# A four-layer transformer: another order of VectorE's and ScalarE's work around the output projections and mixers

**Trace summary.** The page is one execution under the profiler, slowest core; times in us unless marked ns, Lnnn a source line. Parts: engine busy times, 40 slices in busy tenths (PEclk is TensorE's granted clock), DMA queues, the critical chain, the costliest instruction groups (busy, mean ns, idle before and its releaser), DMA issues.

```text
span 1263.3 us, 26315 instructions
## 1 busy us (share of the span) xinstructions
PE 1239.6 (98%) x10099; PEld 1181.9 (94%) x10099; DVE 870.0 (69%) x1690; ACT 684.0 (54%) x1329; POOL 127.2 (10%) x142
## 2 busy tenths in 40 slices
PE   7999999999999999999999999999999999999999
PEld 6888999999996789999998889999999889999998
DVE  5888677777766867777677867666565666766553
ACT  5666455545465646555446765555345765555432
POOL 0000300001300030000462003000120001100000
PEclk9999999999999999999999999999999999999999
DMA  7323355434542135554467334555454333555551
GB/s 315 134 101 115 120 173 189 171 131 171 199 152 92 68 103 198 185 181 148 169 221 263 102 133 167 189 180 199 181 186 153 117 130 115 191 176 191 196 175 64
DMA packets 31567, 203.46 MB, mean 161 GB/s; under 512 B 3616, under 2 KB 4640, under 8 KB 10864
## 3 DMA queue, kind: packets, MB, share of 16 engines
q1 hardware_dynamic: 30096, 197.83, 44.1%
q0 software_dynamic: 800, 3.21, 0.7%
q10 hardware_dynamic: 576, 1.11, 0.3%
HBM read 201.09 MB, written 1.05 MB: 160 GB/s over the span
## 4 chain that ended last, share of the span: by engine, by line
PE 83%; DVE 9%; ACT 5%; issue 2%; POOL 0%; DMA 0%; SPq 0%; ACTq 0%; DVEq 0%
PE ps L709 24%; PE ps L710 23%; PE ps L711 23%; DVE w_lo L1771 5%; ACT w_hi L1300 2%; PE ps L1110 1%; PE ps L1078 1%; PE ps L1095 1%; PE ps L802 1%; PE ps L1056 1%; PE ps L803 1%; PE ps L804 1%; DVE h L1833 1%; PE ps L923 1%; PE ps L927 1%
## 5 line engine op out<-in xcount | busy, mean ns | idle before, releaser
L1771 DVE TENSOR_TENSOR w_lo<-raw,w_hi 128x1024 fp32r<-128x1024 f32 (+2 forms) x394 | 465.6, 1214 | 133.4 <-ACT w_hi L1300 132.6
L1300 ACT ACTIVATE w_hi<-raw 128x1024 fp32r<-128x1024 f32 (+2 forms) x394 | 379.0, 1002 | 178.7 <-PE ps L711 174.8
L709 PE MATMUL ps<-x_hi,w_hi 128*128 128x256 f32 (+2 forms) x1384 | 400.3, 289 | 11.4 <-DVE w_lo L1771 10.6
L710 PE MATMUL ps<-x_lo,w_hi 128*128 128x256 f32 (+2 forms) x1384 | 393.3, 284 | 0.0
L711 PE MATMUL ps<-x_hi,w_lo 128*128 128x256 f32 (+2 forms) x1384 | 392.8, 284 | 0.0
L709 PEld LDWEIGHTS ps<-x_hi,w_hi 128*128 128x128 f32 x1384 | 261.7, 189 | 17.6 <-issue 12.5
L710 PEld LDWEIGHTS ps<-x_lo,w_hi 128*128 128x128 f32 x1384 | 261.5, 189 | 0.6
L711 PEld LDWEIGHTS ps<-x_hi,w_lo 128*128 128x128 f32 x1384 | 261.5, 189 | 0.0
L709 PE MATMUL ps<-X_x_hi,w_hi 128*128 128x256 f32 (+2 forms) x568 | 162.4, 286 | 1.9 <-DVE h L1833 1.3
L710 PE MATMUL ps<-X_x_lo,w_hi 128*128 128x256 f32 (+2 forms) x568 | 160.9, 283 | 0.0
L711 PE MATMUL ps<-X_x_hi,w_lo 128*128 128x256 f32 (+2 forms) x568 | 160.6, 283 | 0.0
(11 more groups left out here) (310 smaller groups left out, 1769.4 us busy)
## 6 DMA issues: line engine op xcount, KB each, us to landing
raw<-in_weights SPq DMA_DIRECT2D x160, 1024.0 KB, 4.8
raw<-in_weights SPq DMA_DIRECT2D x32, 704.0 KB, 4.1
raw<-in_weights SPq DMA_DIRECT2D x4, 832.0 KB, 4.5
E_bias<-in_even_bias POOLq DMA_DIRECT2D x4, 768.0 KB, 8.5
cst<-in_consts SPq DMA_DIRECT2D x1, 1144.0 KB, 6.6
h<-in_tokens ACTq DMA_DIRECT2D x4, 272.0 KB, 6.3
raw<-in_weights SPq DMA_DIRECT2D x2, 512.0 KB, 6.1
out<-h SPq DMA_DIRECT2D x8, 128.0 KB, 4.8
```

Source lines behind the costliest of these rows:

```text
L709: pe.matmul(target, hi, xs[0], start=start, stop=False)
L710: pe.matmul(target, hi, xs[1], start=False, stop=False)
L1300: act.activation(w_hi[:, to + a:to + b], raw[:, fr + a:fr + b], ACT.Copy).then_inc(hi_made, 1)
L1771: dve.tensor_tensor(w_lo[:, to + a:to + b], raw[:, fr + a:fr + b], w_hi[:, to + a:to + b].bitcast(F32), ALU.subtract).then_inc(lo_made, 1)
```

**Old kernel.**

| what | value |
|---|---|
| time, median of three runs | 1264.72 us (1264.2 to 1266.04) |
| time of the profiled execution | 1265.07 us, its span 1263.3 us |
| TensorE (PE) busy | 1239.6 us, 98% of the span |
| VectorE (DVE) busy | 870.0 us, 69% |
| ScalarE (ACT) busy | 684.0 us, 54% |
| weights split, low part (L1771) | 465.6 us on VectorE, 394 instructions, 1214 ns mean |
| weights split, high part (L1300) | 379.0 us on ScalarE, 394 instructions, 1002 ns mean |
| granted TensorE clock | full in all 40 slices |

**Reference program.**

```python
def reference(x, ...):
    x = first_block(x, ...)     # differential attention + conv FFN, latent attention + conv FFN
    return second_block(x, ...) # even mixer + squared-ReLU MLP, odd mixer + squared-ReLU MLP

def second_block(x, ...):
    for layer in range(DEPTH):
        h = rms_norm_2(x, g_mix[layer])
        if layer % 2 == 0:
            x = x + even_mixer(h, ...)   # ends with einsum("bse,ed->bsd", y, w_out)
        else:
            x = x + odd_mixer(h, ...)    # likewise
        h = rms_norm_2(x, g_mlp[layer])
        x = x + squared_relu_mlp(h, w_up[layer], w_down[layer])
    return x
```

**Patch.** In the output projections VectorE adds all of the residuals 0 to 3 before it makes the low parts of slot 3, and the low parts of the next layer's first two slots come between the later residuals and low parts of x. ScalarE begins the split of the next layer's first slot when TensorE has finished with slot 2 of the projection (a new semaphore, `slot_read`) instead of after block 4, and ahead of the high part of block 4. The Ln/Exp table is loaded after out0 and out1 instead of before. In the mixers VectorE's refills come one step later; in the even mixer the gain's sum and the transposes of the norm's factor move to a later place in TensorE's stream, and the copy of the latter to the end of the step on ScalarE.

```diff
--- before.py
+++ after.py
@@ -137,6 +137,7 @@
 SUB_AT = (9, 11, 13, 17, 19, 21, 25, 27)
 OUT_AT = (10, 12, 14, 18, 20, 22, 26, 28)
 PAIRS = 8
+OUTS = ("a_o", "b_o", "e_o", "f_o")
 
 
 class Part:
@@ -293,6 +294,7 @@
         bias_in = [sem(f"bias_in{i}") for i in range(4)]
 
         done = sem("done")
+        slot_read = sem("slot_read")
         summed = sem("summed")
         head_sq = sem("head_sq")
         scored = sem("scored")
@@ -812,15 +814,16 @@
                     mixed_part(st, 0, c)
                     mixed_part(st, 1, c)
                 norm_sum(n)
-                if a.name == "E":
-                    gain_sum()
                 for s in range(2, a.last + 1):
                     for c in range(KC):
                         mixed_part(st, s, c)
-                    if s == 2:
+                        if a.name == "E" and (s, c) == (2, 2):
+                            gain_sum()
+                        if a.name == "E" and (s, c) == (3, 2):
+                            turn_rstd(a)
+                    if s == 2 and a.name == "O":
                         turn_rstd(a)
-                        if a.name == "O":
-                            forget_gate()
+                        forget_gate()
                     if a.name == "O":
                         if s == 4:
                             forget_turn()
@@ -1000,7 +1003,9 @@
                 for half in range(2):
                     for b in range(4, 8):
                         for c in range(4 * half, 4 * half + 4):
-                            out_part(st, a, b, c)
+                            mm = out_part(st, a, b, c)
+                    if half == 0:
+                        mm.then_inc(slot_read, 1)
 
             def out_part(st, a, k, c):
                 operand, x_sem, x_at = src[st.name]
@@ -1025,6 +1030,7 @@
                 mm = passes(bank(bank_of(st, k), 0, st.n), s, slice(w0, w0 + P), operand(c, st.n), c == 0, c == KC - 1)
                 if c == KC - 1:
                     mm.then_inc(done, 1)
+                return mm
 
             def pair_steps(a, s):
                 for n in pair_at(SCORES_AT, a, s):
@@ -1387,11 +1393,8 @@
                             second_rstd()
                         else:
                             forget_weights()
-                    if s == 2:
-                        act.wait_ge(rcol_turned, a.rcol_turned + 1)
-                        act.activation(a.o["rcol"][:, 0:2].unsqueeze(2),
-                                       bank(2, 0, 32).rearrange("p (t c) -> p t c", t=2)[:, :, 0:1],
-                                       ACT.Copy).then_inc(rcol_made, 1)
+                    if s == 2 and a.name == "O":
+                        turned_rstd(a)
                     if a.name == "O":
                         forget_step(s)
                     for u in unit_summed(a, s):
@@ -1414,6 +1417,8 @@
 
                         for half in range(2):
                             whole(st.slot0 + st.slots + 2, half)
+                    if s == 2 and a.name == "E":
+                        turned_rstd(a)
                     if s <= a.last:
                         refill(st, s)
 
@@ -1423,13 +1428,13 @@
                 act.wait_ge(done, st.turn + 4)
                 for slot_at, half in ((n0 + 3, 0), (n0 + 3, 1)):
                     whole(slot_at, half)
+                name, = AFTER[st.name]
                 for k in range(8):
-                    for name in AFTER[st.name]:
-                        raw_hi(X[name], st, 0, k)
                     if k == 4:
-                        act.wait_ge(done, st.turn + 5)
+                        act.wait_ge(slot_read, 1 + OUTS.index(st.name))
                         for half in range(2):
                             whole(n0 + 4, half)
+                    raw_hi(X[name], st, 0, k)
                 act.wait_ge(done, st.turn + 8)
                 for half in range(2):
                     whole(n0 + 5, half)
@@ -1559,6 +1564,12 @@
                 if s == 6:
                     act.wait_ge(summed_up, 1)
                     act.activation(oO["c2"][:, :], bank(7, 0, SEQ), ACT.Copy, scale=-8.0).then_inc(gate_a, 1)
+
+            def turned_rstd(a):
+                act.wait_ge(rcol_turned, a.rcol_turned + 1)
+                act.activation(a.o["rcol"][:, 0:2].unsqueeze(2),
+                               bank(2, 0, 32).rearrange("p (t c) -> p t c", t=2)[:, :, 0:1],
+                               ACT.Copy).then_inc(rcol_made, 1)
 
             def head_square(a, u):
                 b, at = (u % 3) * SEQ, qk_block(a, u) * SEQ
@@ -1734,16 +1745,16 @@
             norm_rstd(N["ffn0"])
             act.preload_act_table(ACT.Silu)
             linear(ST["in0"])
+            linear(ST["out0"])
             act.preload_act_table_set("natural_log_exp_and_others")
-            linear(ST["out0"])
             latent_stage(ST["b_in"], atB, xB)
             out_stage(ST["b_o"])
             norm_rstd(N["ffn1"])
             act.preload_act_table(ACT.Silu)
             linear(ST["in1"])
-            act.preload_act_table_set("natural_log_exp_and_others")
             act.wait_ge(gains_made, 1)
             linear(ST["out1"])
+            act.preload_act_table_set("natural_log_exp_and_others")
             mixed_stage(ST["e_in"], atE, xE, N["final"])
             out_stage(ST["e_o"])
             linear(ST["up0"])
@@ -1925,29 +1936,31 @@
                         pair_lo(a, x, k)
                     for u in unit_summed(a, s):
                         head_scale(a, u)
-                    if s <= a.last:
-                        refill(st, s)
+
+                    if 2 <= s <= a.last + 1:
+                        refill(st, s - 1)
                     if s == a.last + 2:
                         for half in range(2):
                             whole(st.slot0 + st.slots + 2, half)
 
             def out_stage(st):
                 n0 = st.slot0
+                name, = AFTER[st.name]
                 for k in range(4):
                     residual(st, 0, 4, k)
-                    if k % 2:
-                        whole(n0 + 3, k // 2)
+                for half in range(2):
+                    whole(n0 + 3, half)
                 for k in range(4):
-                    for name in AFTER[st.name]:
-                        raw_lo(X[name], 0, k)
-                for k in range(4, 8):
+                    raw_lo(X[name], 0, k)
+                whole(n0 + 4, 0)
+                residual(st, 0, 4, 4)
+                whole(n0 + 4, 1)
+                for k in range(5, 8):
                     residual(st, 0, 4, k)
-                    for name in AFTER[st.name]:
-                        raw_lo(X[name], 0, k)
-                    if k in (4, 5):
-                        whole(n0 + 4, k - 4)
-                for half in range(2):
-                    whole(n0 + 5, half)
+                    raw_lo(X[name], 0, k - 1)
+                whole(n0 + 5, 0)
+                raw_lo(X[name], 0, 7)
+                whole(n0 + 5, 1)
 
             def whole(slot_at, half):
                 dve.wait_ge(hi_made, 2 * slot_at + half + 1)
```

**Predicted.** TensorE was taken to bound the kernel; 5 (projections) + 0.8 (tables) + 0.4 (gain sum) + 0.5 (mixers), less something for new waits, made about 6 us: 1258.7 us, range 1255.3 to 1262.8 us.

**After the run.** The edit saved 0.9% of the run time.

| kernel | median (us) | runs | ratio to before, 95% interval |
|---|---|---|---|
| before | 1264.95 (1264.2 to 1266.04) | 4 | |
| after | 1253.62 (1252.12 to 1254.98) | 4 | 0.991, 0.9892 to 0.9927 |

The change makes the kernel 11.3 us faster, about twice what was forecast. The page of the kernel after: its first part, the chain that ended last by engine, and the two groups of the weight split (idle time before them at the end).

What follows compares the result with a forecast made beforehand.

Steps and rivals of the forecast that it cites:

- TensorE bounds the kernel: Whole kernel: TensorE is the limit, idle for only 23.7 us of 1263.3 us.
- Its idle time is all that can be won: Whole kernel: reordering VectorE and ScalarE can give back gaps in TensorE's 23.7 us idle time and nothing else.
- The stops in the projections: Output projections: some 1.4 us of the third's 1.95 us of stops goes; four have alike gaps, so about 5 us.
- The earlier split: Third projection: split begun at its half and earlier refill bring the next layer's second slot about 1.5 us earlier; 0.9 us goes.
- The tables: Two table loads (1.28 us each) ahead of a split TensorE waits for: moved into a ScalarE wait, about 0.8 us back.
- The gain's sum: Gain sum moved behind three products: saves most of its 0.6 us wait for GpSimd, 0.4 us in the sum.
- The mixers: Even and odd mixer: low parts a step later let maxima and norms go first, perhaps 0.5 us in all.
- The other side: Mixers: value slots refilled three steps before use; later refills cost TensorE about 1 us, ten times: 1268 us; slower 0.10.

**Why the forecast had the right direction and half of the size.**

The kernel took 1253.62 us, where 1258.7 us (1255.3 to 1262.8 us) was forecast: 11.3 us less than before instead of 6 us.

**The main cause.** Two reorderings of VectorE's work share the gain about evenly. One is the mixers' refills one step later: with these alone put back in the changed kernel, it took 1259.78 us, 6.2 us more, and with these alone changed the kernel before got 3.7 us faster. The other is the order around the output projections, with the earlier split that feeds it: with both alone the kernel took 1260.16 us, 4.6 us less than before. By stage (from its first product to the next stage's first, the same matmuls looked up in one trace of each kernel) the refills gave 4.6 us alone and 5.5 us when put back, the projections 5.4 us; which of the two is larger is not told. Both work alike: VectorE runs its stream in order, and low parts of weights that were not yet needed stood ahead of what TensorE was about to need. In the odd mixer two low parts of 2.36 us, after 2.36 us of waiting for ScalarE's high parts, stood ahead of the stored q and k; in the third projection one of 1.75 us, after 1.34 us of waiting, stood ahead of residuals 2 and 3.

**TensorE bounds the kernel: right. Its idle time is all that can be won: wrong.** The forecast took the 23.7 us in which no matmul ran as what a reordering can give back. TensorE's work did not change (10099 matmuls), and its waits in the even and odd mixer, the projections and the table stretches nearly all went; but idle time fell by 7.0 us only, and 4.3 us came out of rows that count as busy, since matmul rows overlap and a stop shows only in part between them.

**The stops in the projections: the sum right, by luck in its parts.** In the third projection TensorE's loads stopped three times, 1.95 us in all; the forecast had 1.4 us of it go and took the four projections as alike, about 5 us. With the projections alone changed, the third and fourth with the layer behind them got 2.15 and 2.05 us shorter by stage; the stops for a residual, the last low part of x and the second slot all went, the second of them against the forecast that it may stay or grow. In the first and second only 0.57 and 0.67 us were won (the pace of in1 left out, see below). There the residual's stop went for good (0.56 and 0.59 us of the weight loads), and so did those at the start of the next layer (0.68 us, and 0.28 and 0.66 us), but in their place came a wait of 0.65 and 0.84 us of the loads (0.43 and 0.63 us by the matmul rows) for GpSimd's last sum of squares. Nor were the gaps alike: of the 0.93 us of idle time in a_o and the start of in0, 0.33 and 0.22 us belong to stops that stand in the kernel after too. In sum 5.4 us: two projections were put too low and two too high.

**The earlier split is the larger part of that.** The forecast gave the order and the earlier split one common price. With the order kept and the split begun at block 4 as before, the kernel took 1257.15 us, 3.5 us of the 11.3 us lost; by stage 1.6 us of the projections' 5.4 us are then left. The low parts of the next layer's first slot stand ahead of residuals 4 to 7, so an engine that waits for them holds up all behind them. The earlier split with the old order was not tried.

**The tables: right in kind, half as much again.** 0.8 us was forecast; out0 and out1 got 0.47 and 0.73 us shorter. The load now stands in a wait of ScalarE that is long enough: 1.44 us remain of it in the even mixer. The Trainium skill, "ScalarE: Activation LUTs", section "What ACT_TABLE_LOAD costs", gives about 1283 ns for one load; the trace has 1.28 us.

**The gain's sum: its stop went, but what was moved with it cost more.** 0.4 us was forecast for its move, out of a wait of 0.60 us for GpSimd, and that wait did go. But with this, the transposes' move and the tables alone, the even mixer got 0.28 us longer, since the copy of the norm's factor, moved behind a square on ScalarE, came 1.87 us late for TensorE. Only beside the later refills does it pay: 2.20 us together against 1.71 us for the refills alone.

**The mixers: this step failed.** The forecast put them at "perhaps 0.5 us in all, since later refills can also be missed". With the gain's sum in its new place they gave 2.20 us in the even mixer, 2.12 us in the odd one and 0.84 us at the head of the fourth projection, where the odd mixer's last pairs still run: 5.2 us, and 4.6 us with the refills alone. Two errors lie in the step. It took the danger for as large as the gain without reading how far the low parts lay ahead of their use; no wait for a low part came up in either mixer. And it went by idle time (1.19 and 1.89 us) for what there was to win: when the refills alone removed a stop of 0.78 us before a head sum, all later matmuls came 1.05 us sooner, so idle rows leave out part of what a stop costs.

**The other side did not come about.** Ten refills missed for 1 us each, 1268 us, stood against the forecast; no kernel with the later refills shows one.

**The parts don't add up, and only some of it is explained.** Alone they gave 4.6, 3.7 and 0.4 us, 8.7 us against 11.3 us. 0.77 us is the joint gain in the even mixer (2.20 less 1.71, plus 0.28), as the traces show. The other 1.8 us are not settled. The 95% intervals of the four times are 1.2 to 2.2 us to either side, so they may be noise. They would also fit stage in1, which took 0.9 us longer in the trace of every changed kernel and so counts three times in the sum of the parts and once in the whole, but only if the kernel before is always that fast there, and not just in the one execution that was traced.

That pace of in1 stays open too: no wait stands there, the granted clock is 1.00, and yet the mean distance of two recorded matmuls in its steady part was 119.4 ns in the trace of before and 120.3 ns in that of after. Such a jump need not come from the change: behind its first quarter out0 ran at 125.4 ns with the refills alone and with the whole change and a later norm sum, and at 126.7 ns in the six other traces, though neither of these edits touches out0.

**What to carry to other kernels.**

On an engine that runs in order, put work for the far future behind what the bounding engine needs next, and look above all for an instruction that first waits for another engine and then runs long: it delays all behind it by both. Once such work comes first on purpose, what feeds it must start early too, else its wait is handed on. And price a stop of TensorE by how far the same matmul moves between two traces, since idle time shows only part of it.

**What the runs showed of the hardware that was not expected.**

VectorE's filled gaps cost GpSimd. With the same 142 instructions GpSimd was busy 127.2 us before and 140.6 us after; with the projections alone changed it was 139.6 us, with the refills alone 128.3 us. Its adds ahead of in0's sum of squares, and VectorE's low parts there, before:

```profile
154.31 0.93 POOL L2406 TENSOR_TENSOR acc<-acc,sq 128x272 f32<-128x272 f32 x1
...
156.10 0.86 POOL L2406 TENSOR_TENSOR acc<-acc,sq 128x272 f32<-128x272 f32 x1
...
156.50 2.68 DVE L1771 TENSOR_TENSOR w_lo<-raw,w_hi 128x1024 fp32r<-128x1024 f32 x2 [0.18 <-ACT w_hi L1300]
```

And after, with VectorE's rows of the same time and TensorE's sum that waited:

```profile
152.30 1.79 POOL L2419 TENSOR_TENSOR acc<-acc,sq 128x272 f32<-128x272 f32 x1
154.24 0.65 POOL L2417 TENSOR_TENSOR sq<-h 128x272 f32<-128x272 f32 x1
154.97 1.62 POOL L2419 TENSOR_TENSOR acc<-acc,sq 128x272 f32<-128x272 f32 x1
...
152.23 1.23 DVE L1782 TENSOR_TENSOR w_lo<-raw,w_hi 128x1024 fp32r<-128x1024 f32 x1 [0.51 <-ACT w_hi L1306]
...
154.31 1.66 DVE L1782 TENSOR_TENSOR w_lo<-raw,w_hi 128x1024 fp32r<-128x1024 f32 x1
...
156.65 0.73 PE L1124 MATMUL ps<-acc,ones 128*128 128x272 f32 x2 [0.43 <-POOL acc L2419]
```

The add took 0.86 to 0.93 us before and 1.62 to 1.79 us after. Which row begins second decides which one gets longer. The add at 152.30 us began behind the low part of 152.23 us: it took 1.79 us, and the low part kept its 1.23 us. The low part at 154.31 us began behind the square of 154.24 us: it took 1.66 us, and the square kept its 0.65 us. Over the whole traces, of GpSimd's 49 adds of squares those that began during a low part (17 before, 25 after) took 1.30 to 1.79 us, and the others (32 and 24) 0.74 to 0.94 us. VectorE's low parts of 128x1024 that began during a GpSimd row (38 and 32) took 1.57 and 1.60 us on average, and all others 1.17 to 1.23 us. So VectorE's new order put eight more adds behind low parts.

The Trainium skill, "SBUF — State Buffer", section "Who interferes with whom", says that a VectorE instruction with two SBUF inputs contends with a GpSimd instruction that reads SBUF, through a shared read interface. The trace agrees: low parts have two SBUF inputs, and where they meet GpSimd's rows, one of the two rows takes longer. That this share of GpSimd's time is what gave back the gain at the head of in0 and in1 was not tried by itself; when TensorE's sum was moved out of its way, VectorE's next low part became the wait.
